# A decoder trunk: token rows normed first, the memory's norm, keys and values moved into the first recurrence chunk

## What was changed

The token rows are loaded first, then the first recurrence unit, the memory's rows, the two units of its keys and values, and the rest. The token norm becomes norm 0 and the memory's norm 1; the memory's rows and squares lie in a part of the experts' buffer that is still unused, and its transposes use four PSUM banks of their own. TensorE turns the memory's rows between the two projections of the first chunk and makes keys and values after the second; ScalarE stores them in the first chunk, ahead of the high halves of the second and third unit. GpSimd's main list is as it was: powers of norm 0, powers of norm 1, then the low halves of the units.

```diff
-        NORM_TILES = [MT, NT, NT, NT, NT, NT]
+        NORM_TILES = [NT, MT, NT, NT, NT, NT]
...
-            sp.dma_start(xs[:, 0:MT, :], mem.rearrange("(t p) d -> p t d", p=P)).then_inc(mem_in, 16)
...
-            for n in range(0, INA + RING):
+            load_unit(INA)
+            sp.dma_start(mem_rows, mem.rearrange("(t p) d -> p t d", p=P)).then_inc(mem_in, 16)
+            for n in (KV0, KV0 + 1):
+                load_unit(n)
+            for n in range(INA + 1, INA + RING):
                 load_unit(n)
...
                 for c in range(RB):
                     first(c)
+                    if c == 0:
+                        kv_jobs()
+                        high(INA + 1)
+                        high(INA + 2)
...
-            norm(0, lambda t: act.wait_ge(mem_in, 16), lambda t: xs[:, MT + t, :])
-            act.wait_ge(n_ms, MT)
-            norm(1, lambda t: act.wait_ge(h_in[t], 16), lambda t: arena[:, (2 + t) * D:(3 + t) * D])
+            norm(0, lambda t: act.wait_ge(h_in[t], 16), lambda t: arena[:, (2 + t) * D:(3 + t) * D])
             high(INA)
-            kv_jobs()
-            high(INA + 1)
-            high(INA + 2)
+            act.wait_ge(n_ms, NT)
+            norm(1, lambda t: act.wait_ge(mem_in, 16), lambda t: mem_squares[:, t, :])
             recurrence()
...
-            norm(0, memT, "mem")
-            norm(1, hnT, "mix0")
+            norm(0, hnT, "mix0")
+            norm(1, memT, "mem")
             channel_vectors()
...
                     project(c, 1, gelu_bank(c)).then_inc(a_ug, 1)
+                    if c == 0:
+                        memory_keys()
                     pe.wait_ge(a_ug, c + 1)
                     pe.sem_inc(unit_used, 1)
+
+                def memory_keys():
+                    pe.wait_ge(n_ev, MT + NORM_BASE[1])
+                    kv_keys()
+                    for m in range(MT):
+                        kv_values(m)
...
                 for c in range(RB):
                     inputs(c)
+                    if c == 0:
+                        turn_rows(1)
...
             turn_rows(0)
-            pe.wait_ge(n_ev, MT)
-            kv_keys()
-            turn_rows(1)
-            for c in range(MT):
-                kv_values(c)
             pe.wait_ge(rows_lo, 2)
```

More of the change, by code:

```diff
@@ L128, in build @@
         w_down = [expw[:, s, UPW:EXPW] for s in range(2)]
+        mem_rows = expw[:, 0, 0:MT * D].rearrange("p (t d) -> p t d", t=MT)
+        mem_squares = expw[:, 0, MT * D:2 * MT * D].rearrange("p (t d) -> p t d", t=MT)
         wgr = sb("wgr", [P, 2, KC, NG + NE])
@@ L524, in powers @@
                     pool.tensor_tensor(rstd[:, t:t + 1], msq[:, t:t + 1], mhalf[:, 0:1], ALU.pow).then_inc(n_rs, 1)
-                    if n in (1, 3) and t >= 2:
+                    if n in (0, 3) and t >= 2:
                         low_rows(n // 2, t - 2)
@@ L645, in squares @@
             def squares(n, t, into):
-                act.activation(into(t), (xs if n == 0 else h)[:, t, :], ACT.Square,
+                act.activation(into(t), (mem_rows if n == 1 else h)[:, t, :], ACT.Square,
                                accum_out=ssq[:, t:t + 1]).then_inc(n_sq, 1)
@@ L651, in norm @@
                 nt = NORM_TILES[n]
-                split = n in (1, 3)
+                split = n in (0, 3)
+                source, rows = (mem_rows, mem_rows) if n == 1 else (h, xs)
                 for t in range(nt + 3 if split else nt + 1):
@@ L660, in norm @@
                         act.wait_ge(n_rs, t + NORM_BASE[n])
-                        if n == 1 and t == 1:
-                            act.wait_ge(n_tr, MT)
-                        act.activation(xs[:, t - 1, :], (xs if n == 0 else h)[:, t - 1, :], ACT.Copy, scale=rstd[:, t - 1:t]
+                        act.activation(rows[:, t - 1, :], source[:, t - 1, :], ACT.Copy, scale=rstd[:, t - 1:t]
                                        ).then_inc(n_xs, 1)
@@ L1081, in norm @@
                     if t >= 1:
-                        b = 2 * ((t - 1) % 2)
+                        b = 2 * ((t - 1) % 2) + (4 if n == 1 else 0)
                         dve.wait_ge(n_tr, t + NORM_BASE[n])
@@ L1086, in norm @@
                                           v(g).unsqueeze(2).to_broadcast([P, KC, P]), ALU.mult).then_inc(n_ev, 1)
-                if n in (1, 3):
+                if n in (0, 3):
                     for t in range(2, NT):
@@ L1536, in turn_rows @@
             def turn_rows(n):
+                rows, first = (mem_rows, 4) if n == 1 else (xs, 0)
                 for t in range(NORM_TILES[n]):
-                    b = 2 * (t % 2)
                     pe.wait_ge(n_xs, t + 1 + NORM_BASE[n])
-                    if t >= 2 or n == 1:
+                    if t >= 2:
                         pe.wait_ge(n_ev, t - 1 + NORM_BASE[n])
-                    turn_row(xs[:, t, :], b).then_inc(n_tr, 1)
+                    turn_row(rows[:, t, :], first + 2 * (t % 2)).then_inc(n_tr, 1)
             def turn_row(row, b):
```

## The computation

```python
mem_n = rmsnorm(mem, mem_norm_g)
h = x
for i in range(2):
    hn = rmsnorm(h, norm_mix_g[i])
    kv = (mem_n @ w_mem_kv[i]).reshape(B, MEM_LEN, 2, MEM_HEADS, MEM_HEAD_DIM)
    if i % 2 == 0:
        u_x, u_g, q_mem = jnp.split(hn @ w_in_a[0], [768, 1536], axis=-1)
        tok = rglru_mixer(u_x, u_g, ...)      # conv of 4, two gates, scan over time
    else:
        ...                                   # causal differential attention
    mo = memory_attention(q_mem, kv[:, :, 0], kv[:, :, 1])
    h = h + jnp.concatenate([tok, mo], axis=-1) @ w_out[i]
    h = h + hier_moe(rmsnorm(h, norm_ffn_g[i]), ...)   # 16 experts, gathered tokens
return rmsnorm(h, final_norm_g)
```

## Where the time went without the edit

| | before |
|---|---|
| time, median of 3 | 972.88 us (972.80 to 972.89) |
| profiled execution: time, span | 971.43 us, 969.7 us |
| TensorE busy | 828.7 us (85%) |
| VectorE, ScalarE, GpSimd busy | 440.8, 471.4, 405.8 us |
| keys: 32 products, start and length | 17.32, 9.18 us |
| 16 transposes of token rows at 26.79 | 1.94 us |
| values: 32 products, start and length | 36.35, 8.04 us |
| first recurrence product | 44.68 us |
| one chunk of the recurrence, later on | 13.3 us |

### Profiler output for the unedited kernel

One profiled execution on the slowest core, in us unless ns is written; L12 is line 12 of the kernel. 1 busy time (PEld: TensorE's weight loads), 2 busy tenths in 40 slices (PEclk: granted clock), 3 DMA queues, 4 the chain that ended last, 5 costly groups with the idle time before them and its releaser, 6 DMA issues.

```text
span 969.7 us, 10402 instructions
## 1 busy us (share of the span) xinstructions
PE 828.7 (85%) x3928; PEld 603.8 (62%) x3928; DVE 440.8 (45%) x648; ACT 471.4 (49%) x694; POOL 405.8 (42%) x260
## 2 busy tenths in 40 slices
PE   4899997899389999998599998886899399999970
PEld 3666665578267766665477896554677266776740
DVE  1667787524444554333700003756433645554416
ACT  4446767723146656543623224875523245665621
POOL 2410002150145676640313343776640247677532
PEclk9899998899679999999699999986999599999995
DMA  7222236011749999957225222000013568999826
GB/s 293 86 78 76 98 103 234 23 44 58 275 155 343 347 369 367 350 202 311 87 88 217 88 88 87 1 1 1 23 44 131 205 264 331 364 362 370 304 85 251
DMA packets 35667, 174.58 MB, mean 180 GB/s; under 512 B 8320, under 2 KB 10016, under 8 KB 19360
## 3 DMA queue, kind: packets, MB, share of 16 engines
q1 hardware_dynamic: 23600, 152.10, 41.9%
q0 software_dynamic: 9984, 19.13, 5.7%
q10 hardware_dynamic: 2032, 2.67, 0.8%
HBM read 164.82 MB, written 24.25 MB: 195 GB/s over the span
## 4 chain that ended last, share of the span: by engine, by line
PE 71%; ACT 7%; DVE 6%; DMA 6%; POOL 5%; issue 4%; SPq 0%; DVEq 0%; POOLq 0%; ACTq 0%; PEldq 0%
PE ps L1533 35%; PE ps L1814 19%; PE ps L1719 7%; DMA ring<-in_units 4%; PE ps L1776 3%; POOL ring_low L499 2%; PE ps L1546 1%; ACT ring_high L724 1%; DMA xs_all<-xs_rows,small 1%; PE ps L1933 1%; POOL hnT_low L511 1%; DMA arena<-expert_rows 1%; PE ps L1924 1%; PE ps L1790 1%; DVE expw L1223 1%
## 5 line engine op out<-in xcount | busy, mean ns | idle before, releaser
L499 POOL TENSOR_TENSOR ring_low<-ring,ring_high 128x2048 fp32r<-128x2048 f32 (+1 forms) x17 | 75.7, 4453 | 107.5 <-ACT ring_high L724 107.4
L1533 PE MATMUL ps<-expw,hnT 128*128 128x512 f32 x256 | 115.3, 593 | 0.6 <-ACT hnT L960 0.6
L1533 PE MATMUL ps<-expw_low,ring_high 128*96 128x512 f32 (+1 forms) x256 | 105.0, 410 | 7.5 <-issue 3.7
L1533 PE MATMUL ps<-expw_low,ring_low 128*96 128x512 f32 (+1 forms) x256 | 100.5, 393 | 0.0
L1533 PE MATMUL ps<-hnT_low,ring_high 128*96 128x512 f32 (+1 forms) x256 | 100.5, 393 | 0.0
L724 ACT ACTIVATE ring_high<-ring 128x2048 fp32r<-128x2048 f32 (+1 forms) x27 | 48.1, 1786 | 89.7 <-DMA ring<-in_units 89.7
L1814 PE MATMUL ps<-ring_high,arena_low 128*128 128x512 f32 x240 | 81.8, 409 | 2.8 <-DVE arena_low L1330 2.8
L543 POOL TENSOR_TENSOR expw_low<-expw,arena_low 128x2048 fp32r<-128x2048 f32 x12 | 61.9, 5155 | 38.7 <-ACT arena_low L704 38.7
L1533 PEld LDWEIGHTS ps<-expw,hnT 128*128 128x128 f32 x256 | 46.3, 190 | 47.4 <-issue 47.2
L1814 PE MATMUL ps<-expw_low,arena_low 128*128 128x512 f32 x176 | 71.9, 409 | 0.0
L1814 PE MATMUL ps<-arena_low 128*128 128x512 f32 x192 | 66.0, 416 | 4.7 <-DVE arena_low L1330 4.7
(11 more groups left out here) (271 smaller groups left out, 1896.7 us busy)
## 6 DMA issues: line engine op xcount, KB each, us to landing
expw<-in_experts SPq DMA_DIRECT2D x76, 1024.0 KB, 9.7
ring<-in_units SPq DMA_DIRECT2D x31, 1024.0 KB, 4.8
ring<-in_experts SPq DMA_DIRECT2D x20, 1024.0 KB, 9.9
arena<-expert_rows SPq DMA_DIRECT2D x16, 512.0 KB, 7.0
xs_rows<-arena SPq DMA_DIRECT2D x8, 512.0 KB, 12.2
h<-in_x SPq DMA_DIRECT2D x4, 512.0 KB, 10.2
out<-xs_all SPq DMA_DIRECT2D x4, 512.0 KB, 2.6
bias_rows<-hnT ACTq DMA_DIRECT2D x6, 192.0 KB, 6.0
```

Source lines behind the costliest of these rows:

```text
L499: pool.tensor_tensor(part(ring_lo, n), part(ring, n), part(ring_hi, n).bitcast(F32), ALU.subtract).then_inc(unit_lo, 1)
L1533: ins = mm(dst, lhsT, rhs, start=(k == 0), stop=(k == len(pairs) - 1))
```

## A guess before measuring

TensorE was taken to bound the time from the second chunk's projection on: its start 6.8 us late plus 2 us for each of two idle stretches, +11 us in sum, forecast 983.0 us, range 977.0 to 988.0.

## On the chip

New time over old: 1.0108, so slower.

The changed kernel takes 984.05 us (982.45 to 984.58) against 972.88 us before: a ratio of 1.0108, 95% interval 1.0096 to 1.0120. It is slower by 11 us.

The account below looks back on a forecast made before the run.

Parts of the forecast that it names:

- The sum behind the forecast: Second chunk's projection 6.8 us late, plus 2 us for each of two TensorE idle stretches: +11 us, carried to the end.
- The start of the recurrence: At the kernel's head: token rows come earlier, so the recurrence starts near 29.3, 15 us earlier than 44.68.
- The 3 us given to that order: First unit, before the recurrence: GpSimd's low half behind memory's powers and ScalarE's squares after the high half, about 3 us more.
- Nothing leaves TensorE's list: Before the second projection TensorE still has 11.3 us of first-chunk products, 2.2 of transposes, 14.5 of keys and values, ending near 57.3.
- The stall: Ahead of the second projection: a store (0.4), high half (1.48) and low half (3.44) with gaps, 5.5 us.
- The slow products: At the first and second projections: TensorE slow after idling some 10 us and 5.5 us, 2 us counted for each.
- The way to the other side: Recurrence at 25, clock up, second projection at 55.1: 972.0 us, not slower; chances: faster 0.05, within 0.2% 0.04.
- The 174 ns: Memory products run at 174 ns each (23 in the 4 us from 40 on), 11.1 us for all.
- The start at 25 us: At the kernel's head, in the strongest case against a slowdown: the recurrence starts at 25.

## Looking back

### Why the prediction was right

**The forecast was 983.0 us, and the kernel took 984.05.** The sum behind the forecast came to 10.8 us, rounded to 11; added to 972.88 us this gives 983.9, and nothing was said of the 0.9 us by which the forecast lies lower. The main cause is a wait that the new place of keys and values makes in front of the second chunk's projection, and the slow products that follow it. The ring of weight units has three slots; with the keys' and values' weights in two of them during the first chunk, the second unit can be loaded, split and used only after them. TensorE stands still for 5.3 us and then needs 7.91 us for 24 products that took 5.74 before. With those weights loaded elsewhere and the second unit split early, all else as changed, the kernel took 976.47 us beside 973.62 us for the kernel before: the excess falls from 11.2 to 2.9 us. With memory's products put back ahead of the recurrence, token rows still first, it took 976.11 us. Both runs stand 2.5 to 2.9 us above the kernel before, so that much of the loss is not this wait.

**The start of the recurrence was put at 29.3 us; it came at 29.37.** The steps were right: the first token tile stored at 10.75 (put at 10.5), and the first unit's low half held on GpSimd behind memory's two powers. The 3 us given to that order were shown alone: with the low half taken first, the first projection began at 26.38 and the kernel took 980.97 us.

**Nothing leaves TensorE's list.** It was argued that 11.3 us of the first chunk's products, 2.2 of transposes and 14.5 of keys and values all still stand ahead of the second projection. They measured 11.1 (13.8 less the 2.7 of slow products told below), 1.75 and 14.4. So the 15.3 us gained at the start could not be kept: before, TensorE made the keys from 17.3 to 26.5 while the first half of the token rows was normed and waited to be turned, and now it is idle from 19.2 to 29.4 us.

**The stall was put at 5.5 us and measured 5.3**: a store of 0.38, a high half of 1.38 along the chain and a low half of 3.43, with gaps. The reason given was double, and both parts count: the ring slot is freed only by the keys, and ScalarE makes the high half only behind the stores of keys and values. With the high half taken ahead of the values' stores the stall was 2.7 us, and the kernel took 980.18 us beside 972.51 us for the kernel before on that chip; the 2.7 us left are the load that starts only when the keys release the slot (4.70 us).

**The slow products were put at 2 us for each idle stretch; they measured 2.7 and 2.2.** They were the one term that was a guess in size, and it came out too small by 0.9 us in all. After 10.2 us and after 5.3 us of idleness the products came every 0.43 us, later every 0.23. The second case is at a granted clock of 0.50 between 64 and 68 us, the 1.2 GHz level, and at 1.00, the 2.4 GHz level, from 70 us on. With added transposes filling the second stretch, the same projection behind the same stall took 5.77 us, and the kernel, filled in both stretches, took 981.46 us. In the first stretch the transposes ended 4.5 us too soon and the projection still took 7.32 us; as it took 7.22 us in an execution without any added transposes (the one with the high half ahead of the values' stores), its price is not a fixed one, and filling did not show its cause. The Trainium skill, "TensorE: Matmul & The Clock Gate", section "What's actually happening", has the array at half its clock by default and at full clock once it has been busy. The spacing in this trace agrees: 0.43 and 0.23 us are nearly two to one.

**The way to the other side did not come about.** That was a time of 972.0 us, no slower than before, if memory's products ran at 174 ns each and the recurrence started at 25 us. The products ran at 222 ns at full speed (14.2 us of work for 64). The 174 ns was a misreading: it took 23 products for the 4 us from 40 us on, by adding the counts of two windows, 11 and 12; one window over the same 4 us has 21, and the products at its two ends reach beyond it. From 39.68 us on, 21 products of the values took 4.70 us. The start at 25 us could not be either: ScalarE's high half of the unit ends at 22.9 and GpSimd's low half takes 3.4, so that even with the better order the start was 26.4.

### What to carry to other kernels

Work that is moved off the head of a kernel is not saved if the same engine must still do it before the point from which it runs without a gap: compare that point's time, not the first product's. When an operand takes a ring slot for longer, write down when the slot's next tenant is loaded and split, and on which engine's list the splitting stands; the stall is the length of that chain less the work that can be done meanwhile. Count the products behind an idle stretch too: the stretches of 10.2 and 5.3 us here cost 2.7 and 2.2 us again. These prices vary: in one execution a stretch of 10.2 us cost 1.5 us (7.22 for 5.7) and one of 2.7 us nothing (5.76).

### What was not expected of the hardware

The granted clock is given as 1.00 between 29 and 35 us of the changed kernel, where products came every 0.43 us, and as 0.50 between 64 and 68 us, where they came at the same spacing. In another execution, the one with GpSimd's low half first, it reads 0.50 between 27 and 30 us, in its first projection. So at the head of a trace the spacing of products of one shape tells the clock, and the clock's row may not.

Small VectorE operations were held up by GpSimd's subtraction: before, an operation on 96x8 values took 3.31 us at 40.31, beside a low half that ran from 40.16 to 43.60, and the first of the convolution, at 51.23, took 3.36 us; after the change, with GpSimd idle there, they took 0.16 and 0.54 us. With memory's products put back ahead of the recurrence, a low half ran again beside the latter, from 52.20 us, and it took 3.35 us again. VectorE's busy time fell from 440.8 to 431.8 us for the same instructions, and none of it showed in the time. The Trainium skill, "GPSIMD Engine Reference", section "Key points", says that GpSimd shares its SBUF interfaces with VectorE, with contention for VectorE's two-port modes or two SBUF inputs. The trace agrees that VectorE is held up, until the low half ends; the low halves themselves took 3.44 to 3.54 us there and 3.42 to 3.43 in the changed kernel where VectorE was idle. The convolution's operation has one tile as input beside its factors, and no run here shows which mode it ran in.
